# Seven-product groups: the sum u2 with two buffers, and ahead of C21 in VectorE's order

**Profile.** The page is one execution under the profiler, slowest core; times in us unless marked ns, Lnnn a source line. Parts: engine busy times, 40 slices in busy tenths (PEclk is TensorE's granted clock), DMA queues, the critical chain, the costliest instruction groups (busy, mean ns, idle before and its releaser), DMA issues.

```text
span 1291.9 us, 24804 instructions
## 1 busy us (share of the span) xinstructions
PE 1266.9 (98%) x10305; PEld 1238.3 (96%) x10305; DVE 888.9 (69%) x1277; ACT 542.4 (42%) x853; POOL 37.4 (3%) x64
## 2 busy tenths in 40 slices
PE   9999999999999999999999999999999999989997
PEld 8999999999999998999999999899999999989996
DVE  6746687698888887422596567967898888871225
ACT  6432125555444445422453412364644444452222
POOL 3000002000000000000030000100000000000000
PEclk9999999999999999999999999999999999999999
DMA  9122225203333332121352222242223333232221
GB/s 305 53 67 82 66 67 168 82 29 95 91 99 99 99 99 91 65 90 59 123 167 82 83 67 66 73 162 66 82 74 98 97 95 98 65 101 65 89 90 70
DMA packets 144566, 120.16 MB, mean 93 GB/s; under 512 B 5624, under 2 KB 141064, under 8 KB 144200
## 3 DMA queue, kind: packets, MB, share of 16 engines
q1 hardware_dynamic: 141408, 108.97, 27.2%
q0 software_dynamic: 2752, 9.05, 2.3%
q10 hardware_dynamic: 296, 0.56, 0.1%
HBM read 113.87 MB, written 4.69 MB: 92 GB/s over the span
## 4 chain that ended last, share of the span: by engine, by line
PE 92%; DVE 3%; DMA 2%; ACT 1%; issue 1%; SPq 0%; DVEq 0%; ACTq 0%
PE ps L650 20%; PE ps L652 20%; PE ps L651 20%; PE ps L1055 9%; PE ps L1056 8%; PE ps L1057 8%; DMA w_raw<-in_w_in 1%; PE ps L682 1%; PE ps L817 1%; PE ps L844 1%; PE ps L860 1%; DMA w_raw<-in_w_down 1%; DVE r_pre L1569 1%; PE ps L904 1%; PE ps L779 1%
## 5 line engine op out<-in xcount | busy, mean ns | idle before, releaser
L1492 DVE TENSOR_TENSOR w_lo<-w_raw,w_hi 128x1024 fp32r<-128x1024 f32 (+1 forms) x144 | 165.1, 1161 | 184.3 <-ACT w_hi L1124 184.0
L1055 PE MATMUL ps<-t_hi,g_whi 128*128 128x272 f32 x896 | 260.5, 291 | 2.5 <-ACT g_whi L1354 0.8
L1056 PE MATMUL ps<-t_hi,g_wlo 128*128 128x272 f32 x896 | 258.7, 289 | 0.0
L1057 PE MATMUL ps<-t_lo,g_whi 128*128 128x272 f32 x896 | 258.1, 288 | 0.0
L650 PE MATMUL ps<-h_hi,w_hi 128*128 128x272 f32 x832 | 247.2, 297 | 0.7 <-DVE evac L1575 0.4
L652 PE MATMUL ps<-h_lo,w_hi 128*128 128x272 f32 x832 | 239.9, 288 | 0.0
L651 PE MATMUL ps<-h_hi,w_lo 128*128 128x272 f32 x832 | 239.6, 288 | 0.0
L1124 ACT ACTIVATE w_hi<-w_raw 128x1024 fp32r<-128x1024 f32 (+1 forms) x144 | 142.5, 1007 | 167.4 <-DMA w_raw<-in_w_down 132.2
L650 PE MATMUL ps<-f_hi,w_hi 128*128 128x272 f32 x704 | 204.5, 291 | 7.9 <-DVE f_lo L2002 6.4
L652 PE MATMUL ps<-f_lo,w_hi 128*128 128x272 f32 x704 | 203.9, 290 | 0.0
L651 PE MATMUL ps<-f_hi,w_lo 128*128 128x272 f32 x704 | 203.9, 290 | 0.0
(11 more groups left out here) (209 smaller groups left out, 2060.1 us busy)
## 6 DMA issues: line engine op xcount, KB each, us to landing
w_raw<-in_w_in SPq DMA_DIRECT2D x52, 512.0 KB, 3.7
w_raw<-in_w_down SPq DMA_DIRECT2D x36, 512.0 KB, 3.4
g_blk<-in_w_gate SPq DMA_DIRECT2D x64, 256.0 KB, 3.1
g_blk<-in_w_up SPq DMA_DIRECT2D x64, 256.0 KB, 3.2
w_raw<-in_w_out SPq DMA_DIRECT2D x16, 512.0 KB, 3.4
w_raw<-in_w_gate SPq DMA_DIRECT2D x12, 512.0 KB, 3.8
w_raw<-in_w_up SPq DMA_DIRECT2D x12, 512.0 KB, 3.6
w_raw<-in_w_down SPq DMA_DIRECT2D x16, 256.0 KB, 2.7
```

What stands on the lines that cost most here:

```text
L1055: pe.matmul(out, wh, t_hi[i][:, k, :], start=begins and k == 0, stop=False, skip_group_check=True)
L1056: pe.matmul(out, wl, t_hi[i][:, k, :], start=False, stop=False, skip_group_check=True)
L1057: mm = pe.matmul(out, wh, t_lo[i][:, k, :], start=False, stop=(k == 3), skip_group_check=True)
L1492: vec.tensor_tensor(w_lo[s][:, 0:nk, :], w_raw[s][:, 0:nk, :], w_hi[s][:, 0:nk, :], ALU.subtract)\
```

**Starting point.**

| what | value |
|---|---|
| time, median of 3 runs | 1295.33 us (1294.92 to 1296.78) |
| span of the profiled execution | 1291.9 us |
| TensorE (PE) busy | 1266.9 us, 98% |
| VectorE (DVE) busy | 888.9 us, 69% |
| ScalarE (ACT) busy | 542.4 us, 42% |
| share of PE in the chain that ended last | 92% |
| matmuls of the groups (L1055, L1056, L1057) | 896 each, about 290 ns each |
| stretch of the groups in layer 0, 335 to 510 us | PE busy 173.76, DVE 143.15, ACT 78.40 of 175.00 us |

**Task.**

```python
h = rmsnorm(x, g_pre_ffn)
f = jax.nn.silu(h @ w_gate) * (h @ w_up)
x = x + rmsnorm(f @ w_down, g_post_ffn)
```

**Change tried.** The buffer u2 becomes two, by the parity of the group; the second lies in the place of r_post. The sum u2 of group m, for all but the first, is issued by VectorE right after C12 of group m - 1, ahead of C21 of group m - 1; before, it stood behind that C21 and behind the low part of A11B11 of group m + 1. All counts of the semaphore c_sums are adapted: u2 of group m is now the sum number 5m (1 for group 0), and C21 of group m is number 5m + 6 (5m + 5 for the last). The instructions and their sizes stay the same.

```diff
+def u2_count(m):
+    return 5 * m if m else 1
+
+def c21_count(m):
+    return 5 * m + 6 if m + 1 < GROUPS else 5 * m + 5
...
-        u2 = sb("u2", [P, H2], F32, place["evac1"] + H2 * 8)
+        u2 = [sb(f"u2_{i}", [P, H2], F32, where) for i, where in enumerate((place["evac1"] + H2 * 8, place["r_post"]))]
...
                     elif i == S3T3:
-                        after(c_sums, 5 * (m - 2) + 5)
+                        after(c_sums, c21_count(m - 2))
...
                     elif i == S1T1:
-                        after(c_sums, 5 * m + 1)
+                        after(c_sums, u2_count(m))
...
                 def sum_u2(m):
                     product(vec, l, m, S2T2)
                     after(p1_kept, m + 1)
-                    if m:
-                        after(c_sums, 5 * m)
-                    vec.tensor_tensor(u2[:], ps[:, banks_of(m)[1], 0:H2], kept[m % 2][:], ALU.add).then_inc(c_sums.sem, 1)
+                    if m >= 2:
+                        after(c_sums, c21_count(m - 2))
+                    vec.tensor_tensor(u2[m % 2][:], ps[:, banks_of(m)[1], 0:H2], kept[m % 2][:], ALU.add).then_inc(c_sums.sem, 1)
...
                         out_c21(n - 1)
                     if m < GROUPS:
                         low_part(m, A11B11)
-                    sum_u2(n)
+                    if n == 0:
+                        sum_u2(0)
...
                     out_c12(n)
+                    if m < GROUPS:
+                        sum_u2(m)
                 out_c21(GROUPS - 1)
```

More of the change, by code:

```diff
@@ L1079, in down_half @@
                     if pair == 0 and k0 == 0 and half == 0:
-                        after(c_sums, 5 * GROUPS - 5)
+                        after(c_sums, c21_count(GROUPS - 2))
                         after(silu_c, GROUPS)
                     if pair == 1 and k0 == 0 and half == 0:
-                        after(c_sums, 5 * GROUPS)
+                        after(c_sums, c21_count(GROUPS - 1))
                         after(f_made, FT)
@@ L1415, in silu_rest @@
                 def silu_rest(m):
-                    after(c_sums, 5 * m + 5)
+                    after(c_sums, c21_count(m))
                     act.activation(silued[:, H2:], silued[:, H2:], ACT.Silu).then_inc(silu_c.sem, 1)
@@ L1982, in out_c21 @@
                     product(vec, l, m, A22T4)
-                    after(c_sums, 5 * m + 1)
-                    vec.tensor_tensor(c_of(m, 2), ps[:, banks_of(m)[2], 0:H2], u2[:], ALU.add).then_inc(c_sums.sem, 1)
+                    after(c_sums, u2_count(m))
+                    vec.tensor_tensor(c_of(m, 2), ps[:, banks_of(m)[2], 0:H2], u2[m % 2][:], ALU.add).then_inc(c_sums.sem, 1)
                 def gated(m):
```

**After the run.**

| | before | changed |
|---|---|---|
| median of five runs each | 1294.92 us (1293.48 to 1296.78) | 1283.84 us (1280.47 to 1289.38) |
| span of the profiled execution | 1291.9 us | 1278.6 us |
| mean granted TensorE clock of the profiled execution | 0.996 | 0.998 |

What follows compares the result with a forecast made beforehand. The prediction took TensorE, 98% busy, to set the pace in the seven-product stretches. Removing 28 times 0.33 us, 9.2 us (7.0 us by start gap alone), led to 1286.4 us, range 1285.0 to 1288.6.

Steps and rivals of the forecast that it cites:

- the gap was u2's lateness in VectorE's order: Between S3T3 and S1T1, TensorE loses 0.33 us a group because VectorE runs u2 behind C21 and a low part.
- u2 fits into the 0.74 us wait before C21: On VectorE, u2 takes 0.43 us within C21's 0.74 us wait, ending some 1.6 us before S1T1 can start.
- The way to a slower kernel: On VectorE, u2 doesn't fit and delays C21 by 0.43 us in 28 groups: 12 us, 1307.4 us; slower 0.02.
- the second buffer is what the order needs: On VectorE, the second u2 buffer only keeps C21's operand alive; no time of its own was given.
- The term of 28 times 0.33 us: At S1T1 in fourteen groups of each layer, closing the 0.33 us gap gives 9.2 us; start gap alone, 7.0 us.
- the end was said to move along with the groups: The end of the seven-product stretch hangs on the last group's products, so it moves along; no separate size.

**Why the prediction was right in its mechanism and wrong in its range.**

The main cause of the measured outcome: TensorE no longer waits for u2 between product S3T3 and product S1T1, which adds to the bank that u2 reads, in 28 of the 32 groups, 0.30 us in each. The 1344 matmuls of the groups in a layer took 173.93 us from first start to last before and 169.70 us after (169.69 in layer 1), 8.5 us over both layers. The other 2.6 us of the 11.1 between the first medians lie outside the groups.

- That the gap was u2's lateness in VectorE's order: right. The two buffers with the old order left all thirty waits (7.5 us) and gave nothing (1294.28 against 1292.85 us). With one buffer, and u2 moved only ahead of the low part that stood between it and C21, the waits fell to 0.5 us and the kernel took 1283.83 us, although C21 still waited 0.74 us. Before, u2 ended 0.06 to 0.09 us after S1T1 could have started, S1T1 started 0.15 us behind u2's end in all 28 groups, and its second matmul came 0.07 us late; with u2's end 0.28 us ahead, nothing of this was left.
- That u2 fits into the 0.74 us wait before C21 and delays nothing: right. C21 then waits 0.39 us, and u2 ends 1.7 us before S1T1. The way to a slower kernel didn't open.
- That the second buffer is what the order needs: right for this order, where u2 of one group is written before C21 of the group before has read its own. It isn't what the time needs, as the kernel with one buffer shows.
- The term of 28 times 0.33 us: slightly mis-sized. With a plain step of 0.126 us and not 0.12 the gap that was read is 0.31 us, and it belonged to the longer kind: the groups alternate between 0.31 and 0.29 us. 28 times 0.30 is 8.4 us instead of 9.2 us, and the groups gained 8.5 us.
- The step that failed: the end was said to move along with the groups, so the time of everything outside them was taken as fixed, without a reason, with three runs of before that lay 1.9 us apart as the base. Between the two profiles the untouched part moved by 4.8 us: 3.1 us are two stretches of half clock behind TensorE's wait for the low part of f (f feeds the down projection), which the profiled run of before had and that of the changed kernel had not; 0.83 us are a shorter wait for that low part in layer 1; the rest is a shorter wait for a weight and the two ends. Over more runs the kernel before took 1289.8 to 1296.8 us and the changed one 1280.5 to 1289.4 us. A range of 3.6 us couldn't hold that, and whether five runs fell into it was luck.

That the excess over 8.5 us is mostly the clock and not the sums shows in two ways. At a mean granted clock of 0.996 the spans are 1290.5 us (median of 14 runs) and 1281.9 to 1282.2 us: 8.4 us apart. With 20 idle-filling matmuls in front of the down projection's second unit, so that TensorE doesn't stand still there, the kernel before took 1290.75 us and the changed one 1282.69 us: 8.1 us apart. Both agree with the 8.5 us of the groups. How the 2.6 us of the first medians split up is not shown, since one execution of each kernel was traced there.

What stays open: whether the change also makes half-clock stretches rarer. The two direct comparisons both gave more than 8.5 us (11.1 and 11.7), and the mean clock over the runs was 0.9956 and 0.9952 in two sets of the changed kernel, 0.9950 and 0.9936 in two of the kernel before. But the kernel with one buffer, which has the gap closed too, had 0.9942 in four runs. The sets are too small to tell.

Not open is the 0.83 us in layer 1: it is the landing of one transfer and doesn't follow the order of u2. In all seven profiles the load of that block of w_down is issued 1.1 us before the last matmul of the groups. ScalarE then stood idle for it 7.04 us in the kernel before and 6.20 us in the changed one, but only 6.16 us in the kernel before with the 20 matmuls, and 7.38 us in the kernel with one buffer, where the gap is closed. Why the load lands sooner or later is not shown.

**To carry to other kernels.**

Where the bottleneck engine shows the same small gap in every round, compare the start behind the gap with the end of what it needs on the other engine: here 0.37 us earlier was enough (u2's end came 0.09 us too late before, and 0.28 us ahead after), and one swap of two statements did it without a second buffer. Read the loss from several rounds and from starts, not from one rounded row: 0.30 times 28 held to 0.1 us. Before giving a range, look at how much runs of the unchanged kernel differ by the granted clock; compare runs at the same clock, or fill the idle time at which the drop stands.

**What the runs showed of the hardware.**

TensorE's clock fell to half (1.2 instead of 2.4 GHz) at waits of 2.7 to 4.0 us, in some executions and not in others of the same program. In the five profiles without the put-in matmuls (of four kernels) seven of the ten waits for the low part of f came with a granted clock of 0.50: four of the seven that lasted 2.7 to 2.9 us, and all three that lasted 3.6 to 4.0 us. The half clock held for 3.4 us in six cases and 6.8 us in one. With 20 matmuls in the wait, none of four came with it. Timeline of the kernel before, where it falls:

```profile
515.99 0.29 PE L650 MATMUL ps<-f_hi,w_hi 128*128 128x272 f32 x1
516.11 0.29 PE L651 MATMUL ps<-f_hi,w_lo 128*128 128x272 f32 x1
516.24 0.37 PE L652 MATMUL ps<-f_lo,w_hi 128*128 128x272 f32 x1
516.40 0.43 PE L650 MATMUL ps<-f_hi,w_hi 128*128 128x272 f32 x1
516.63 0.43 PE L651 MATMUL ps<-f_hi,w_lo 128*128 128x272 f32 x1
```

The step goes from 0.126 to 0.227 us, not quite double, so 3.4 us at half clock cost 1.5 us (15 matmuls, 0.10 us each). Here the drop comes 1.2 us after TensorE resumed at 515.13, so it doesn't look like part of the wait; over the seven cases it lay between 1.5 us before and 1.3 us after TensorE resumed. Other places have such stretches as well, without a wait of that length in front: 816 us in the second profile of the changed kernel, 820 us in the kernel before with the matmuls, 191 us in the kernel with one buffer.

The Trainium skill, "TensorE: Matmul & The Clock Gate", Part 2, "Back-to-back issue gap", gives N columns / 1.2 GHz for the step at half clock, by which 272 columns take 227 ns; the trace agrees with 0.227 us. For full clock it gives N / 2.4 GHz + 2.5 ns, 116 ns as an estimate, and says that this holds for an isolated matmul, while in a stream of weight loads and matmuls both set the spacing. These fp32r matmuls, each with a weight load of its own, show 126 ns, and the measurement decides.
